# Stick-breaking attention in eleven steps instead of twelve, with the absolute value taken by ScalarE

### What is the reference?

```python
z = jnp.einsum('bhqd,bhkd->bhqk', qi, kk).astype(f32) * (DH ** -0.5)
l1mb = jnp.where(causal, jax.nn.log_sigmoid(-z), 0.0).reshape(B, H, Q_BLOCK, nk, Q_BLOCK)
within = jnp.einsum('bhqnj,js->bhqns', l1mb, tri)
...
after = jnp.einsum('bhqm,mn->bhqn', l1mb.sum(axis=-1), later)
rest = (within + after[..., None]).reshape(B, H, Q_BLOCK, K)
a = jnp.where(causal, jnp.exp(jax.nn.log_sigmoid(z) + rest), 0.0)
outs.append(jnp.einsum('bhqk,bhkd->bhqd', a.astype(vv.dtype), vv))
```

### What was edited?

The absolute value moves from VectorE (`front`, gone) to ScalarE, right behind the copy out of the bank. In each step of ScalarE the exponential and the logarithm come first, then the next block's copy and absolute value, then weight halves, then the exponential of the arguments. Every later station of the pipeline moves one step up, so the stage has N + 3 steps. The splits have a list of their own. The table load goes to the last step of sparse attention, the gate copies of ScalarE one step later, and two waits of TensorE are on the absolute value instead of the softplus.

```diff
--- before.py
+++ after.py
@@ -1541,6 +1541,8 @@
                         high_halves(1)
                     for g, i in ends[s]:
                         product_out(g, i)
+                    if s == N + 1:
+                        logs_and_exps(act)
                     for s_ in highs[s]:
                         high(act, s_)
             @block.vector
@@ -1650,22 +1652,19 @@
...
-            z_full, zs_ok, na, ex, ln, spr, spm, spl_ok, c_full, rest, arg, argm, prob, pv = (
-                sem("s_" + n) for n in ("z_full", "scores_out", "negabs", "exp", "ln", "softplus", "softplus_diag",
+            z_full, zs_ok, size, ex, ln, spr, spm, spl_ok, c_full, rest, arg, argm, prob, pv = (
+                sem("s_" + n) for n in ("z_full", "scores_out", "abs", "exp", "ln", "softplus", "softplus_diag",
...
-            STEPS = N + 4
-            IN_STEP = [3, 3, 1, 1, 1, 1, 1, 1, 0, 3, 3, 2]
+            STEPS = N + 3
+            IN_STEP = [3, 2, 2, 1, 1, 1, 1, 1, 3, 3, 2]
+            SPLIT_IN_STEP = [2, 1, 1, 1, 1, 1, 1, 2, 3, 4, 4]
             mg_steps = [todo[sum(IN_STEP[:n]):sum(IN_STEP[:n + 1])] for n in range(STEPS)]
...
-            mg_splits, n_ = [], 0
-            for st in mg_steps:
-                mg_splits.append(splits[n_:n_ + len(st)])
-                n_ += len(st)
-            mg_splits[-1].extend(splits[n_:])
+            mg_splits = [splits[sum(SPLIT_IN_STEP[:n]):sum(SPLIT_IN_STEP[:n + 1])] for n in range(STEPS)]
...
@@ -1696,7 +1695,7 @@
             def _(pe):
                 def scores(u):
                     if u >= 4:
-                        pe.wait_ge(spr, u - 3)
+                        pe.wait_ge(size, u - 3)
...
@@ -1739,22 +1738,21 @@
                     if s == 1:
                         pe.wait_ge(sparse_low, 1)
                         zero(OUT)
-                    if s == 2:
                         pe.wait_ge(fixed, 2)
-                    if 2 <= s < N + 2:
-                        sums(s - 2)
+                    if 1 <= s < N + 1:
+                        sums(s - 1)
                     if s + 1 < N:
                         scores(s + 1)
-                    if s >= 4:
-                        values(s - 4)
+                    if s >= 3:
+                        values(s - 3)
                     for g, j in mg_steps[s]:
                         if g in branch:
-                            pe.wait_ge(spr, N)
+                            pe.wait_ge(size, N)
                             product_slot(pe, g, j, *branch[g])
                         else:
                             product_slot(pe, g, j, hH, hL)
-                    if 2 <= s < N + 2:
-                        others(s - 2)
+                    if 1 <= s < N + 1:
+                        others(s - 1)
 
             @block.scalar
             def _(act):
@@ -1762,12 +1760,15 @@
                     act.wait_ge(z_full, u + 1)
                     if u >= 5:
                         act.wait_ge(pv, u - 4)
-                    kb = own_key(u)
-                    act.activation(a[u % 5][:, :], bank[Z[u % 4]][:, :], ACT.Copy, scale=r_key[:, kb:kb + 1]).then_inc(zs_ok, 1)
+                    r = r_key[:, own_key(u):own_key(u) + 1]
+                    act.activation(a[u % 5][:, :], bank[Z[u % 4]][:, :], ACT.Copy, scale=r).then_inc(zs_ok, 1)
+                    if u >= 2:
+                        act.wait_ge(spr, u - 1)
+                    act.activation(e[u % 2][:, :], bank[Z[u % 4]][:, :], ACT.Abs, scale=r).then_inc(size, 1)
 
                 def logs(u):
-                    act.wait_ge(na, u + 1)
-                    act.activation(e[u % 2][:, :], e[u % 2][:, :], ACT.Exp).then_inc(ex, 1)
+                    act.wait_ge(size, u + 1)
+                    act.activation(e[u % 2][:, :], e[u % 2][:, :], ACT.Exp, scale=-1.0).then_inc(ex, 1)
                     act.wait_ge(ex, u + 1)
                     act.activation(e[u % 2][:, :], e[u % 2][:, :], ACT.Ln, bias=1.0).then_inc(ln, 1)
...
@@ -1779,36 +1780,29 @@
                     act.activation(a[u % 5][:, :], a[u % 5][:, :], ACT.Exp).then_inc(prob, 1)
 
                 act.wait_ge(sparse_turned, 1)
+                out_of_bank(0)
                 act.copy(oN[0][:, :, :].rearrange("p j c -> p (j c)"), sparse_out[:, :]).then_inc(sparse_high, 1)
-                out_of_bank(0)
-                logs_and_exps(act)
-                act.copy(triR[:, :], const("tri")).then_inc(fixed, 1)
-                act.copy(strictR[:, :], const("strict")).then_inc(fixed, 1)
                 for s in range(STEPS):
-                    if 1 <= s < N + 1:
-                        logs(s - 1)
+                    if s < N:
+                        logs(s)
+                    if s + 1 < N:
+                        out_of_bank(s + 1)
+                    if s == 0:
+                        act.copy(triR[:, :], const("tri")).then_inc(fixed, 1)
+                        act.copy(strictR[:, :], const("strict")).then_inc(fixed, 1)
                     for s_ in mg_splits[s]:
                         high(act, s_)
-                    if 3 <= s < N + 3:
-                        probs(s - 3)
-                    for g, j in mg_steps[s]:
+                    if 2 <= s < N + 2:
+                        probs(s - 2)
+                    for g, j in mg_steps[s - 1] if s else ():
                         if g in DURING and j == 3:
                             b = wait_bank(act, g, 0)
                             empties(act.activation(gates[:, MG.index(g), :], b[:, :], ACT.Copy, scale=r_own), g, 0)
-                    if s + 1 < N:
-                        out_of_bank(s + 1)
 
             @block.vector
             def _(dve):
-                def front(u):
+                def softplus(u):
                     dve.wait_ge(zs_ok, u + 1)
-                    if u >= 2:
-                        dve.wait_ge(spr, u - 1)
-                    kb = own_key(u)
-                    dve.scalar_tensor_tensor(out=e[u % 2][:, :], in0=bank[Z[u % 4]][:, :], scalar=r_neg[:, kb:kb + 1], in1=a[u % 5][:, :],
-                                             op0=ALU.mult, op1=ALU.min).then_inc(na, 1)
-
-                def softplus(u):
                     dve.wait_ge(ln, u + 1)
                     free_halves(dve, u)
                     dve.scalar_tensor_tensor(out=spl[u % 2][:, :], in0=a[u % 5][:, :], scalar=0.0, in1=e[u % 2][:, :],
@@ -1839,12 +1833,10 @@
                                   oN[0][:, :, :].rearrange("p j c -> p (j c)").bitcast(F32), ALU.subtract).then_inc(sparse_low, 1)
                 for s in range(STEPS):
                     if s < N:
-                        front(s)
+                        softplus(s)
+                        parts(s)
                     if 1 <= s < N + 1:
-                        softplus(s - 1)
-                        parts(s - 1)
-                    if 2 <= s < N + 2:
-                        argument(s - 2)
+                        argument(s - 1)
                     for s_ in mg_splits[s]:
                         low(dve, s_)
             return z_full, pv, bank[OUT]
```

### What did one profiled run look like?

The page is one execution under the profiler, slowest core; times in us unless marked ns, Lnnn a source line. Parts: engine busy times, 40 slices in busy tenths (PEclk is TensorE's granted clock), DMA queues, the critical chain, the costliest instruction groups (busy, mean ns, idle before and its releaser), DMA issues.

```text
span 561.9 us, 6946 instructions; the slowest of 8 cores (553.8 to 561.9 us)
## 1 busy us (share of the span) xinstructions
PE 521.1 (93%) x2613; PEld 426.6 (76%) x2613; DVE 352.8 (63%) x452; ACT 300.1 (53%) x427; POOL 108.3 (19%) x56
## 2 busy tenths in 40 slices
PE   2999997899999999999999999996989978999997
PEld 2998865576887888777788888785767766888886
DVE  3946798333243904834456377239886858999993
ACT  4915882736210233241252467776768546888871
POOL 1000000000000946746333129770000000000000
PEclk9999999999999999989999999998999979899999
DMA  8940716597421622431042139668732999999991
GB/s 234 329 168 2 207 55 189 159 325 231 149 75 38 141 75 76 115 87 66 18 171 50 64 89 311 208 208 265 230 114 114 307 283 337 343 326 337 343 299 43
DMA packets 30605, 100.89 MB, mean 180 GB/s; under 512 B 5787, under 2 KB 6043, under 8 KB 30572
## 3 DMA queue, kind: packets, MB, share of 16 engines
q1 hardware_dynamic: 30572, 100.45, 56.3%
HBM read 98.79 MB, written 0.60 MB: 177 GB/s over the span
## 4 chain that ended last, share of the span: by engine, by line
PE 43%; DVE 6%; ACT 4%; DMA 2%; issue 1%; SPq 0%; DVEq 0%; ACTq 0%
PE bank L293 29%; PE bank L1441 3%; DVE wl L270 3%; PE bank L1426 2%; DMA n2gB<-ln_mlp_g 2%; ACT wh L258 1%; PE bank L309 1%; PE bank L1726 1%; PE bank L1398 1%; PE bank L1950 1%; PE bank L1702 1%; ACT pT L1508 1%; PE bank L1402 1%; ACT sB L1537 0%; DVE ssp L1814 0%
## 5 line engine op out<-in xcount | busy, mean ns | idle before, releaser
L270 DVE TENSOR_TENSOR wl<-stage,wh 128x1024 fp32r<-128x1024 f32 (+1 forms) x124 | 147.3, 1214 | 53.9 <-ACT wh L258 52.2
L258 ACT CAST wh<-stage 128x1024 fp32r<-128x1024 f32 (+1 forms) x140 | 143.4, 1046 | 70.0 <-PE bank L293 55.1
L293 PE MATMUL bank<-wh,hH 128*128 128x512 f32 (+2 forms) x272 | 110.1, 405 | 15.9 <-DVE hL L839 10.3
L293 PE MATMUL bank<-wh,hL 128*128 128x512 f32 (+2 forms) x272 | 104.8, 385 | 0.0
L293 PE MATMUL bank<-wl,hH 128*128 128x512 f32 (+2 forms) x272 | 104.7, 385 | 0.0
L270 POOL TENSOR_TENSOR wl<-stage,wh 128x1024 fp32r<-128x1024 f32 x32 | 77.3, 2430 | 32.9 <-ACT wh L258 31.8
L293 PEld LDWEIGHTS bank<-wh,hH 128*128 128x128 f32 x272 | 52.9, 195 | 28.1 <-DVE hL L839 10.3
L256 POOL TENSOR_TENSOR wh<-stage,one 128x1024 fp32r<-128x1024 f32 x15 | 29.0, 1936 | 234.1 <-POOLq L536 179.4
L293 PEld LDWEIGHTS bank<-wl,hH 128*128 128x128 f32 x272 | 52.7, 194 | 9.3
L293 PEld LDWEIGHTS bank<-wh,hL 128*128 128x128 f32 x272 | 52.8, 194 | 7.1 <-issue 0.2
L293 PE MATMUL bank<-hH,wh 128*128 128x512 f32 x128 | 51.5, 402 | 0.0
(11 more groups left out here) (313 smaller groups left out, 838.9 us busy)
## 6 DMA issues: line engine op xcount, KB each, us to landing
stage<-w_up SPq DMA_DIRECT2D x32, 512.0 KB, 11.3
stage<-w_down SPq DMA_DIRECT2D x32, 512.0 KB, 13.0
stage<-w_mg SPq DMA_DIRECT2D x24, 512.0 KB, 6.9
xt<-xt SPq DMA_DIRECT2D x8, 512.0 KB, 11.5
stage<-w_gv SPq DMA_DIRECT2D x8, 512.0 KB, 13.8
stage<-w_gk SPq DMA_DIRECT2D x8, 512.0 KB, 8.6
stage<-w_sk SPq DMA_DIRECT2D x8, 512.0 KB, 4.4
stage<-w_sv SPq DMA_DIRECT2D x8, 512.0 KB, 4.0
```

The costliest lines, as they stand in the source:

```text
L258: ins = eng.copy(dst, src)
L270: eng.tensor_tensor(WL[x_.part][:, :, 0:n], staged(x_), WH[x_.part][:, :, 0:n].bitcast(F32), ALU.subtract).then_inc(w_low[x_.part], 1)
L293: last = pe.matmul(dst, lhs, rhs, start=(j == 0 and n == 0), stop=(j == g.nslots - 1 and n == 5))
```

### How fast was the old version?

| what | value |
|---|---|
| time, median of 3 runs | 563.63 us |
| the profiled execution: its time, its span | 563.7 us, 561.9 us |
| spans of the 8 cores | 553.8 to 561.9 us |
| busy share: TensorE, VectorE, ScalarE | 93%, 63%, 53% |
| stick-breaking stage, first score out of its bank to last product with the values | 372.5 to 429 us |
| weight split, 128x1024: high half by ScalarE, low half by VectorE, mean | 1046 ns, 1214 ns |
| ScalarE, 128x512: exponential of `se`, logarithm, exponential of `sa` | 0.63, 0.64, 0.62 us |
| VectorE, 128x512: softplus, high part, low part, argument | 0.68, 0.43, 0.69, 0.68 us |
| TensorE: one product slot (6 matmuls), a block's scores, a block's values, its 4 sum matmuls | 1.39, 0.89, 0.89, 0.95 us |
| ScalarE table load at 373.2 us | 1.28 us |

### What happened to the run time?

New time over old: 0.9959, so close to no change.

The kernel after takes 561.25 us (median of 22 runs) where the kernel before took 563.56 us in the same comparison: a ratio of 0.9959, 95% interval 0.9943 to 0.9975. It is faster by 2.3 us, clear of the noise, and half of the 4.8 us that were forecast. A second comparison gave 0.9948 (0.9923 to 0.9973), in agreement.

The account below looks back on a forecast made before the run. TensorE, held up by VectorE in the stick-breaking stage, was taken as the bound, with ScalarE limiting the gain. Gains of 3, 1.5 and 1 us less 0.7 us made 4.8 us, hence 558.8 us, range 555.3 to 563.0 us.

Parts of the forecast that it names:

- the side: Whole kernel, direction of the change: faster by over 1% 0.42, within 1% 0.51, slower by over 1% 0.07.
- VectorE's work, the splits above all, makes TensorE wait ahead of the subtraction: Stick-breaking stage, 380 to 420 us: TensorE waits four times for VectorE's subtraction, 6.8 us in all.
- 3 us of the first hole come back: TensorE's idle time ahead of the first subtraction: fewer early weight splits on VectorE return 3 us.
- 1.5 us of the clock come back: Stick-breaking stage, behind the first hole: 1.5 us of the time lost to a lower granted clock returns.
- 1 us of the later holes comes back: Stick-breaking stage, TensorE's idle stretches after the first hole: 1 us returns.
- ScalarE's eight operations more set the new pace of the middle steps: Middle steps: ScalarE, 5.4 us fuller, needs 4.3 us a step, TensorE 4.1; limits the gain.
- 0.7 us lost behind the stage by the later splits: Last four steps, ahead of the merge: four more weight splits than before cost 0.7 us.

### Why the prediction came out wrong

The forecast was 558.8 us, a gain of 4.8 us; measured were 561.25 us, a gain of 2.3 us. The time lies within the stated range of 555.3 to 563.0 us, and the side was right.

**The main cause.** Two parts of the change work against each other. Fewer weight splits on VectorE in the first steps shrink TensorE's hole in front of the first subtraction. A pipeline one step shorter needs the first low part of the softplus a whole step sooner, and opens a new hole at the start. With the new spread of splits alone, in the old pipeline, the stick-breaking stage (from the first score to the last product with the values) takes 52.5 us in place of 57.6, the hole in front of the first subtraction is 1.1 us in place of 3.4, and the kernel is 0.9% faster (ratio 0.9910). With the whole change the stage takes 54.8 us (53.8 in a second profile), because TensorE waits 3.3 us at the start for a chain of table load, two weight halves, copy, absolute value, exponential, logarithm, softplus and its two parts. On 11 of 16 cores, over two profiles, the granted clock is then at half for 3.4 or 6.8 us. With two product slots moved into the first step of the kernel after, and nothing else, that wait is 0.6 us, the clock stays at 1.00, and the stage takes 50.8 us.

Point by point:

- *VectorE's work, the splits above all, makes TensorE wait ahead of the subtraction.* Right. The waits for it fell from 6.8 to 2.2 us, and the first subtraction came 4.6 us sooner.
- *3 us of the first hole come back.* This step failed. The prediction counted VectorE's work ahead of the subtraction, and did not lay ScalarE's and VectorE's first chain beside the three product slots that are left to hide it once `sums`, TensorE's first use of the softplus, comes a step sooner. In the first 20 us of the stage TensorE was idle for 4.46 us before and for 3.33 us after: 1.1 us came back, not 3. The count of splits was off as well: as the programs stand, the first subtraction has two splits ahead of it in place of six, and the second three in place of seven, so four fewer and not three. So VectorE's relief was larger than counted, and the time went to the new chain.
- *1.5 us of the clock come back.* Not dependable: 0.2 us in one profile and 1.7 us in the other, mean of 8 cores each (2.8 us lost before, 2.6 and 1.1 after). In these profiles the clock fell in the stage only where TensorE had one gap of 3.3 us or more, early or late, and the change kept one of 3.3 us. With the longest wait cut to 1.7 us, by the spread of splits alone, no core of eight lost anything.
- *1 us of the later holes comes back.* About right: behind the first 20 us, 3.3 us idle before and 2.2 us after.
- *ScalarE's eight operations more set the new pace of the middle steps.* Not borne out. With the absolute value alone back on VectorE the stage took 54.6 us, between the two profiles of the kernel after; TensorE's idle time fell by 0.5 us and no more. With two product slots moved and ScalarE's work as it is, TensorE was idle for only 2.9 us of the whole stage. ScalarE itself waits for TensorE's scores in those steps, 6.3 us in all.
- *0.7 us lost behind the stage by the later splits.* Not shown. Behind the stage the kernel before took 126.5 us, the kernel after 128.0 us in one profile and 125.8 in another. Fewer weights are loaded within the stage (10.1 MB, against 12.0 with the old spread), but the kernels that load about 10 MB in it and those that load 12 take equally long behind it, 125.6 to 126.6 us.

The sum of the stage, first and second profile: idle 2.2 and 2.1 us less, clock 0.2 and 1.7 us less, together 2.4 and 3.8 us, against a stage shorter by 2.8 and 3.8 us. The two whole comparisons gave 2.3 us and, from the ratio of 0.9948, 2.9 us. Where the 0.5 to 0.9 us between stage and kernel go is not shown.

One length on the new chain was longer than in the kernel before. The first softplus took 1.48 us, not 0.68, on all eight cores, as GpSimd still worked on its last low half beside it. That is 0.8 of the 3.3 us.

### What carries over to other kernels?

When a software pipeline is made a step shorter, add up the first chain through all engines, fills, table load and queued work included, and set it against the work that the bottleneck engine has in the steps before it needs the result; steady-state means of a middle step don't show this hole. If the sum is too long, move filler work into the first step: here two product slots turned a stage of 53.8 to 54.8 us into one of 50.8 us. And when several parts are changed at once, run each alone: here the smallest of them, a list of split counts, gave more by itself than the whole as it was written. The whole with its filler in the right place gave most: a stage of 50.8 us against 52.5. How much of that difference is due to the filler, and how much to the shorter pipeline and the moved absolute value, is not shown, as the old pipeline was not run with its filler moved.

### What did the runs show of the hardware?

- One gap of TensorE of 3.3 us was followed by a fall of the granted clock on 11 of 16 cores; a gap of 3.4 us soon after one of 1.1 us on 8 of 8 (the kernel before); gaps of at most 1.7 us, 4.9 us in sum, on none of 8, and gaps of at most 0.7 us on none of 8. In two more runs of the shorter pipeline with a first gap of 3.3 or 3.4 us it fell on 12 of 16. Where it fell, the loss was 3.4 us or 1.7 us (6.8 or 3.4 us at a granted clock of 0.50), and the stages of the kernel after were 2.3 and 1.1 us longer than without a fall. So the mean length of the stage differs by 1 us between two profiles of one kernel.
- VectorE is held up by GpSimd. A 128x512 cast from SBUF to SBUF took 2.47 us beside a GpSimd subtraction and 0.43 alone; a subtraction with both inputs in SBUF 2.72 against 0.69. A multiplication that had started before GpSimd did took its usual 0.69 us, and GpSimd's two operations then took 5.22 us together, in place of 4.75 in the kernel before. The Trainium skill, page "SBUF — State Buffer", section "Who interferes with whom", says that VectorE and GpSimd share a port pair as an exclusive lock, that casts in a two-port mode and operations with two inputs in SBUF contend for it, and that whoever starts first holds it for the whole instruction. The trace agrees, in both orders of start.
